# A third buffer for the scan's exponentials, and the decayed x made by GpSimd from SBUF

### What does this kernel compute?

```python
xdt = x * dt[..., None]
a_cum = jnp.cumsum(dt * a)                        # within a chunk
...                                               # y_diag from exp(segment sums), C, B and xdt
decay_to_end = jnp.exp(a_cum[:, :, -1:] - a_cum)
chunk_states = jnp.einsum('bctgn,bctgr,bctgrp->bcgrpn', bc, decay_to_end, xdt)
chunk_decay = jnp.exp(a_cum[:, :, -1])
def step(s, inp):
    cs, cd = inp
    return s * cd[..., None, None] + cs, s
...
y_off = jnp.einsum('bctgn,bcgrpn,bctgr->bctgrp', cc, prev, jnp.exp(a_cum))
y = y_diag + y_off
```

### What was edited?

`SEG` gets a third buffer, and ScalarE waits for the outputs of the third unit back, not the second. VectorE's `prep` makes only `xdt`. GpSimd makes `xdt_decayed` from the SBUF tile `xdt` in a new function `decay_x`; its waits have a semaphore of their own, `xdd_ready`. `DTE` is no longer multiplied by the step. `blk_staged` is folded into `v_tok`.

```diff
+        SEG.append(put(seg_r, "seg2", [P, 4, P]))
...
-                sp.wait_ge(x_taken, 4 * CHUNKS + q + 1)
+                sp.wait_ge(xdd_ready, 4 * CHUNKS + q + 1)
                 sp.dma_start(XDD[NS:P, q * 512:(q + 1) * 512], XDD[0:NS, q * 512:(q + 1) * 512]).then_inc(dup_in, 16)
...
+            def decay_x(j):
+
+                c, q = divmod(j, 4)
+                L = chunk(c)[1]
+                pool.wait_ge(x_taken, j + 1)
+                if j >= 4:
+                    pool.wait_ge(y_ready, 2 * j - 6)
+                else:
+                    pool.wait_ge(dexp_ready, 1)
+                dst, src = [t[0:L, q * 512:(q + 1) * 512].rearrange("p (h d) -> p h d", d=HP) for t in (XDD, XDT)]
+                pool.tensor_tensor(dst, src, bc(DTE[0:L, c, q * 8:(q + 1) * 8], HP), ALU.mult).then_inc(xdd_ready, 1)
+
+            for j in range(NG // 2 + 2):
+                decay_x(j)
             decay_c(NG)
             for u in range(NG, PU):
+                if u % 2 and u // 2 + 2 < 4 * CHUNKS:
+                    decay_x(u // 2 + 2)
                 if u < PU - 1:
                     decay_c(u + 1)
                 decay_state(u)
+            for j in range(4 * CHUNKS, 4 * CHUNKS + 2):
+                decay_x(j)
...
+                if g in (0, 2):
+                    decay_x(4 * CHUNKS + 2 + g // 2)
...
-                pe.wait_ge(x_taken, u // 2 + 1)
+                pe.wait_ge(xdd_ready, u // 2 + 1)
...
-                        mm = pe.matmul(out(r), XDT[:, h * HP:(h + 1) * HP], SEG[u % 2][:, r, :],
+                        mm = pe.matmul(out(r), XDT[:, h * HP:(h + 1) * HP], SEG[u % 3][:, r, :],
...
-                if u >= 2:
-                    act.wait_ge(y_ready, u - 1)
+                if u >= 3:
+                    act.wait_ge(y_ready, u - 2)
...
-                for dst, w in ((XDT, DTK), (XDD, DTE)):
-                    ins = dve.tensor_tensor(dst[0:L, q * 512:(q + 1) * 512].rearrange("p (h d) -> p h d", d=HP), x,
-                                            bc(w[0:L, c, q * 8:(q + 1) * 8], HP), ALU.mult)
-                    if w is DTK:
-                        own.mark(ins)
-                ins.then_inc(x_taken, 1)
+                dve.tensor_tensor(XDT[0:L, q * 512:(q + 1) * 512].rearrange("p (h d) -> p h d", d=HP), x,
+                                  bc(DTK[0:L, c, q * 8:(q + 1) * 8], HP), ALU.mult).then_inc(x_taken, 1)
...
-            for p, c in cuts:
-                own.mark(dve.tensor_tensor(DTE[p, c, :], DTE[p, c, :], DTK[p, c, :], ALU.mult))
-            own.wait()
```

More of the change, by code:

```diff
@@ L314, in build @@
         CDB = put(s_r, "decay_by_seq", [P, SB, NH])
+        seg_r = [s_r[0], r3[1]]
         s_r = [bms_at, r3[1]]
@@ L467, in build @@
             sem(n) for n in ("x_turned", "x_taken", "b_turned", "b_taken")]
+        xdd_ready = sem("xdd_ready")
         cb_ready, seg_ready, e_ready, ec_ready, ce_ready, mt_ready = [
@@ L476, in build @@
             sem(n) for n in ("rs_ready", "rope_done", "v_turned", "v_tok")]
-        blk_staged, sc_ready, m_ready, p_exp, p_ready = [
-            sem(n) for n in ("blk_staged", "sc_ready", "m_ready", "p_exp", "p_ready")]
+        sc_ready, m_ready, p_exp, p_ready = [
+            sem(n) for n in ("sc_ready", "m_ready", "p_exp", "p_ready")]
         sc_used = sem("sc_used")
@@ L919, in new_part @@
                 if i == 0:
-                    pe.wait_ge(x_taken, (PU + g) // 2 + 1)
+                    pe.wait_ge(xdd_ready, (PU + g) // 2 + 1)
                     pe.wait_ge(dup_in, 32 * (g // 2 + 1))
@@ L962, in unit_sample @@
                 turns(u)
+                pe.wait_ge(x_taken, u // 2 + 1)
                 pe.wait_ge(mt_ready, u + 1)
@@ L966, in unit_sample @@
                     out = bank(u)[64 * (r % 2):64 * (r % 2) + 64, P * (r // 2):P * (r // 2) + NS]
-                    mm = pe.matmul(out, XDT[0:NS, h * HP:(h + 1) * HP], SEG[u % 2][0:NS, r, 0:NS],
+                    mm = pe.matmul(out, XDT[0:NS, h * HP:(h + 1) * HP], SEG[u % 3][0:NS, r, 0:NS],
                                    start=True, stop=True)
@@ L1045, in scores_sample @@
             def scores_sample(u):
-                pe.wait_ge(blk_staged, 1)
+                pe.wait_ge(v_tok, 2)
                 pe.wait_ge(cache_in[u - UNITS], 64)
@@ L1532, in exps @@
                 L = chunk(c)[1]
-                rows, seg = rows_of(u), SEG[u % 2][0:L, :, 0:L]
+                rows, seg = rows_of(u), SEG[u % 3][0:L, :, 0:L]
                 act.wait_ge(bcast_in[u % 4 if u < PU else g // 2], 16 * (u // 4 + 1 if u < PU else NG + 1))
-                if u >= 2:
-                    act.wait_ge(y_ready, u - 1)
+                if u >= 3:
+                    act.wait_ge(y_ready, u - 2)
                 for r in range(4):
                     h = 4 * g + r
-                    ins = act.activation(SEG[u % 2][0:L, r, 0:L], rows[0:L, r, 0:L], ACT.Relu,
+                    ins = act.activation(SEG[u % 3][0:L, r, 0:L], rows[0:L, r, 0:L], ACT.Relu,
                                          bias=ACA[0:L, c, h:h + 1], scale=-1.0)
@@ L2181, in front @@
                 own.wait()
-                seg = SEG[u % 2][0:L, :, 0:L]
+                seg = SEG[u % 3][0:L, :, 0:L]
                 dve.tensor_tensor(seg, seg, cb.unsqueeze(1).to_broadcast([L, 4, L]),
@@ L2300, in _ @@
             dve.tensor_copy(QS[:, :, :].rearrange("p b (m j) -> p b m j", m=KD),
-                            QT[:, :, SEQ:T].rearrange("p m (b j) -> p b m j", b=SB)).then_inc(blk_staged, 1)
+                            QT[:, :, SEQ:T].rearrange("p m (b j) -> p b m j", b=SB)).then_inc(v_tok, 1)
             def maxima(u, heads, keys, sink):
```

### Where does the old version spend its time?

The page is one execution under the profiler, slowest core; times in us unless marked ns, Lnnn a source line. Parts: engine busy times, 40 slices in busy tenths (PEclk is TensorE's granted clock), DMA queues, the critical chain, the costliest instruction groups (busy, mean ns, idle before and its releaser), DMA issues.

```text
span 2454.1 us, 44674 instructions
## 1 busy us (share of the span) xinstructions
PE 2361.1 (96%) x14968; PEld 2199.0 (90%) x14968; DVE 1819.5 (74%) x3460; ACT 1073.3 (44%) x2050; POOL 889.2 (36%) x512
## 2 busy tenths in 40 slices
PE   6999779999999999999998999999999999999997
PEld 6999659999789999899998998999899999999996
DVE  7975775544966424888998987889478888888887
ACT  5554773347652213333433876888322222222222
POOL 2333354435113343344555443444323222222221
PEclk9999999999999999999999999999999999999998
DMA  4222344432224323234445899999999999999994
GB/s 146 84 83 72 113 145 159 153 129 94 76 69 139 109 78 124 93 108 136 146 150 184 284 325 334 321 334 347 337 325 328 319 302 315 310 308 315 304 314 152
DMA packets 272480, 500.77 MB, mean 204 GB/s; under 512 B 138160, under 2 KB 177104, under 8 KB 271312
## 3 DMA queue, kind: packets, MB, share of 16 engines
q1 hardware_dynamic: 71472, 228.49, 27.8%
q10 hardware_dynamic: 164032, 136.61, 17.1%
q0 software_dynamic: 36864, 134.23, 15.8%
HBM read 423.49 MB, written 76.95 MB: 204 GB/s over the span
## 4 chain that ended last, share of the span: by engine, by line
PE 71%; issue 12%; POOL 5%; ACT 5%; DVE 3%; DMA 3%; ACTq 1%; POOLq 0%; DVEq 0%; SPq 0%
PE ps L1322 25%; PE ps L763 20%; PE ps L1201 11%; PE ps L942 4%; POOL wlo L646 3%; PE ps L982 3%; PE ps L1287 2%; DMA activations<-tmp 1%; POOL a_cum_rows L680 1%; PE ps L910 1%; ACT whi L1415 1%; ACT rinv L1861 1%; PE ps L925 1%; ACT onehot_i L1865 1%; ACT g_block L1880 1%
## 5 line engine op out<-in xcount | busy, mean ns | idle before, releaser
L1415 ACT ACTIVATE whi<-raw 128x1024 fp32r<-128x1024 f32 x373 | 394.2, 1058 | 991.6 <-PE ps L1322 452.6
L646 POOL TENSOR_TENSOR wlo<-raw,whi 128x1024 fp32r<-128x1024 f32 x177 | 440.2, 2488 | 744.0 <-ACT whi L1415 744.0
L1201 PE MATMUL ps<-h_hi,whi 128*128 128x448 f32 x1008 | 375.6, 373 | 11.9 <-POOL wlo L646 7.2
L1201 PE MATMUL ps<-h_lo,whi 128*128 128x448 f32 x1008 | 369.5, 367 | 0.0
L1201 PE MATMUL ps<-h_hi,wlo 128*128 128x448 f32 x1008 | 369.5, 367 | 0.0
L1322 PE MATMUL ps<-act_hi,whi 128*128 128x448 f32 x1000 | 365.2, 365 | 0.0
L1322 PE MATMUL ps<-act_lo,whi 128*128 128x448 f32 x1000 | 365.2, 365 | 0.0
L1322 PE MATMUL ps<-act_hi,wlo 128*128 128x448 f32 x1000 | 365.2, 365 | 0.0
L2644 DVE TENSOR_TENSOR wlo<-raw,whi 128x1024 fp32r<-128x1024 f32 x196 | 240.3, 1226 | 161.7 <-ACT whi L1415 152.2
L657 POOL DMA_INDIRECT row<-pv,row_idx x128 | 163.2, 1275 | 468.8 <-DVE row_acc L2674 446.4
L657 POOL DMA_INDIRECT row<-pu,row_idx x128 | 188.2, 1471 | 249.0 <-DVE row L2635 229.8
(11 more groups left out here) (369 smaller groups left out, 4779.6 us busy)
## 6 DMA issues: line engine op xcount, KB each, us to landing
raw<-wt SPq DMA_DIRECT2D x245, 512.0 KB, 3.5
raw<-pv SPq DMA_DIRECT2D x128, 512.0 KB, 6.1
activations<-tmp ACTq DMA_DIRECT2D x128, 224.0 KB, 3.8
gates_dense<-g_block ACTq DMA_DIRECT2D x7, 4096.0 KB, 14.7
g_tile<-gates_dense ACTq DMA_DIRECT2D x128, 224.0 KB, 4.3
gelu<-activations ACTq DMA_DIRECT2D x128, 224.0 KB, 6.0
a_cum_rows<-decay_sums SPq DMA_DIRECT2D x32, 256.0 KB, 3.1
state_s<-s_in SPq DMA_DIRECT2D x16, 512.0 KB, 6.4
```

Source lines behind the costliest of these rows:

```text
L646: pool.tensor_tensor(lo, raw[n.par][:, :], hi.bitcast(F32), ALU.subtract).then_inc(split_ready, 1)
L1201: mm = pe.matmul(PS[2 * p.par][:, 0:DT], w[slot][:, k, :], x[:, k, 0:DT], start=k == 0 and w is whi and x is HH, stop=k == KD - 1 and w is ...
L1415: act.activation(whi[slot][:, :, :].rearrange("p k c -> p (k c)"), raw[n.par if n.b < N_V else slot][:, :], ACT.Copy)\
```

### How long did it take before?

| | |
|---|---|
| median of three runs | 2463.58 us (2460.16 to 2471.31) |
| the profiled execution, its own time | 2456.11 us |
| its span in the trace | 2454.1 us |
| TensorE busy | 2361.1 us (96%) |
| VectorE busy | 1819.5 us (74%) |
| ScalarE busy | 1073.3 us (44%) |
| GpSimd busy | 889.2 us (36%) |
| granted TensorE clock, mean | 0.99 |

### What did the forecast say?

VectorE was taken as nearly full in the prompt scan (6.0 us a pair), the change closing a 6.8 us loop with GpSimd. Terms 8 - 1.5 + 4 + 5, about +16 us, gave 2479 us, between 2464 and 2491; slower: 0.70.

### Did it help?

Run time went up by 0.96%.

| | before | after |
|---|---|---|
| median of nine runs | 2460.16 us (2455.04 to 2475.64) | 2485.58 us (2476.76 to 2503.53) |
| the profiled execution | 2456.11 us | 2476.76 us |
| its span | 2454.1 us | 2474.6 us |

The ratio is 1.0096, with a 95% interval of 1.007 to 1.0122: the kernel became slower by some 24 us. (The three runs shown ahead of the prediction are among the nine of before. The profiled execution of the changed kernel is its fastest one; it is 20.6 us slower than the profiled one of before.)

What follows compares the result with a forecast made beforehand.

Steps and rivals of the forecast that it cites:

- The loop in the scan: Prompt scan: decayed x ahead of C product and state decay closes a GpSimd-VectorE loop, 6.8 us against 6.0; ten pairs, +8 us.
- the end of the scan behind them: Last two pairs of the prompt scan, without the loop: give back 1.5 us.
- The start: Scan start: first decayed x waits behind a weight split, state product 6.5 us late, some 2.5 won back: +4 us.
- The end: Scan end: sample-row copy and state loads follow the last state decay; projection and state products about 5 us later.
- The way to the other side: GpSimd's share stays hidden, VectorE's 5.2 us a pair rules; 9.5 us back against 9 lost, stays 2463; within 0.5%: 0.23.

### Why was the prediction right, and where it was sized wrong?

The main cause of the slowdown, 2460.16 to 2485.58 us, is where the new multiplication stands in GpSimd's fixed order, and not how much work it is: with the same work only moved, the ratio to the kernel before fell from 1.0096 to 0.9974 (0.9943 to 1.0005). In the scan the order costs 15.1 us against the same kernel with the multiplication moved, so that a scan that could have been 12 us shorter than before became 3.1 longer; at its start it costs 6.8 us. Together that is 21.9 us, where scan, start and the stage behind them lost 17.9. Behind the scan the change cost 9.2 us; some 6 of them come from a halved TensorE clock, and no moving of work brought back more than 2.6 of the 9.2.

**The loop in the scan: right, and somewhat too dear.** The prediction said that GpSimd would make the decayed x after VectorE's x and ahead of the C product and the state decay that VectorE needs next, closing a loop of 6.8 us a pair against 6.0, worth 8 us in ten pairs. The trace of the changed kernel shows the loop: GpSimd waits 1.88 us for x, then VectorE 1.44 us for the state decay, 6.52 us a pair, and ten pairs cost 5.5 us; the end of the scan behind them, forecast to give back 1.5 us, gave back 0.6. The term was mis-sized mainly because the multiplication took 1.04 us, not 1.25: it was priced by a GpSimd product of as many elements that takes 1.27 us, but that repeats its operand in another direction and writes over its input. With the multiplication moved behind the state decay a pair took 4.99 us and the scan 79.8 us instead of 94.9; this shows that the order, not the load, made the loop. The Trainium skill, "GPSIMD Engine Reference", section "4.1 Engine selection", puts two-input operations at about twice VectorE's time on GpSimd; here it was 1.04 us against 0.68 us for 128x512 products of x, 1.5 times, with GpSimd reading SBUF and VectorE a PSUM bank.

**The start: right.** The prediction had the first decayed x wait for a weight split, 6.5 us late, 2.5 of them won back in the first chunk. Counted from GpSimd's copy of the sample rows ahead of the scan the first state product came 5.6 us later, and from there to the first of the ten pairs 1.8 us less passed: 3.8 us against the 4 forecast. It left out that the clock fell in this wait of 6.62 us too, to 0.50 until about 277 us; what that cost was not measured by itself. With the first two decayed x ahead of the split, the product began 9.3 us after that copy, not 16.1.

**The end: right in sign, half in size.** The prediction gave 5 us for the copy of sample rows and the state loads that now stand behind the last state decay. It was 9.2. The wait itself grew by 3.5 us, from 2.27 to 5.77, and the one for the states fell from 1.15 to 0.73. What the prediction left out is the clock, the some 6 us that remain of the 9.2: TensorE's clock fell to 1.2 GHz in that wait and stayed there for over 11 us; at that clock twelve z matmuls and eight state products take 4.6 us, against 2.5 at 2.4 GHz (both in the run with the third buffer alone). The Trainium skill, "TensorE: Matmul & The Clock Gate", section "What's actually happening", says that the throttled clock is the default and that activity releases it; filling the wait with 40 matmuls kept 2.4 GHz behind it, so the trace agrees. The stage was no shorter for it, though (179.3 us): in the next wait, 3.01 us for the states, the clock fell after all.

What trips that fall is only partly settled. The clock fell in every variant with the third buffer that I ran. With the decayed x for the first sample rows made earlier, the wait shrank to 2.96 us and the clock fell all the same. With the third buffer alone on the old kernel it fell 1.4 us behind a wait of 1.96 us, with TensorE busy and ahead of a second wait of 2.22 us, and the stage behind the scan took 175.1 us against 167.6. Before the change there were waits of 2.27 and 1.15 us and no fall. So the length of one wait does not decide it, and most of the 9.2 us cannot be put down to GpSimd's order. Which waits trip the clock, whether earlier state loads would spare it, and whether it falls with two buffers and GpSimd's multiplication well placed, stays open and was not tried.

**The way to the other side** was that GpSimd's share would stay hidden and VectorE's 5.2 us a pair rule. That did not happen here, but it did once the multiplication was moved (4.99 us).

**The sum.** Forecast 2479 us, measured 2485.58. The forecast started from 2463.58, the median of three runs: it added 16 us where the medians of nine runs differ by 25.4. In the profiled executions the stage lost 5.5 - 0.6 + 3.8 + 9.2 = 17.9 us against the 16 forecast, and 3.0 us more were lost behind it, for which no run shows the cause. That the 16 came so near is in part luck: the loop was priced 2.5 us too high and the end 4.2 us too low.

### What carries over to other kernels?

When work moves to an engine with idle time, its place in that engine's fixed order can count more than the idle time, as it did here: put it behind whatever another engine needs next, and give it its own slack (here its result is first needed three units later). Where several instructions of two engines wait on each other in turn, add up one round of the loop rather than each engine's load. And look at what stands behind the stage: a scan shortened by 13.5 us ran into state loads that kept the DMA engines full, and 10.4 us of it were gone.

### What did the runs show of the hardware?

A wait of TensorE costs more than its length when the clock falls in it: z matmuls of 288 columns started 0.24 us apart at 1.2 GHz against 0.13 us at 2.4 GHz. The length of a wait did not decide whether it fell: behind one of 1.96 us the clock fell 1.4 us later, with TensorE at work, in the kernel with the third buffer alone; behind one of 2.27 us in the kernel before it stayed at 2.4 GHz. GpSimd took 1.04 us for a 128x512 float product from SBUF in which each value of an operand is repeated along 64 neighbours, and 1.27 us for one in which a block of 128 is repeated four times and the result written over the input; no run shows which of the two differences makes the time.
